# Attention in pairs of groups: exponential and mask product on 1024 columns

## The chip, the cores and the metric

The kernel runs on the 8 cores of one Trainium2 chip, each core with its own share of the queries and no exchange between cores. The metric is the device time in microseconds of the slowest core. One profiled execution gives the span of each core and the trace of the slowest, core 5; all rows here are of that core, and their times count from the start of its span.

## The reference

One layer of a hybrid block on x of shape (2, 4096, 2048). The part that matters here is the attention of branch B: an indexer scores all admissible keys for each query, the 256 best are kept, and 16 heads attend over those keys.

```
logits = einsum("bthd,bsd->bths", qib, k_idx).astype(f32) * IDX_DIM ** -0.5
score = einsum("bth,bths->bts", wib * IDX_HEADS ** -0.5, relu(logits))
_, sel = lax.top_k(where(adm, score, -inf), 256)
q_lat = einsum("bthd,chd->bthc", qb, w_uk)
att = einsum("bthc,btkc->bthk", q_lat, c_sel) * B_HEAD_DIM ** -0.5
p = softmax(where(valid, att, -inf))
o = einsum("bthc,chd->bthd", einsum("bthk,btkc->bthc", p, c_sel), w_uv)
```

Branch A mixes positions in blocks of 128 (a spatial gate: layer norm of v, a 128x128 product over positions for each of 8 channel groups, a bias, and a product with u). Gates, an output projection, a SwiGLU and a final norm follow.

## The kernel before, in words

Each core has 1024 queries (8 blocks of 128) and all 4096 keys of its batch entry. Every engine has a program written out by hand; the engines meet only through counting semaphores, and each engine runs its instructions strictly in the order of its program. The stages run one after the other: the norm and latents of all tokens, the projections and indexer scores with the choice of the keys (a mask `MT` of ones and zeros per block, turned so that keys lie on partitions), the attention, the merge of the branches, the output projection and the FFN.

**Attention.** Per head h there are 8 query blocks i, and block i looks at the first i + 1 segments of 512 keys. A (block, segment) is a *group*; there are 36 a head (`NH`), 576 in all (`NG`), numbered G, and n is the number within the head. Blocks end at n = 0, 2, 5, 9, 14, 20, 27, 35. For each group
- TensorE makes the logits, keys on partitions: four matmuls of 128 columns (`qk`, L698 to L709, the matmul is L708) into one of four PSUM banks, `ps[G % 4]`, three groups ahead (`AHEAD`, L255);
- ScalarE takes the exponential, 512 columns (L956), into `Es[G % 4]`;
- VectorE multiplies with the mask (L1199) into `PTs[G % 4]`;
- TensorE sums the values, four matmuls of 129 columns, the last column being the row sum (`pv`, L711 to L724, the matmul is L722), into bank 4 or 5 by block;
- where a block ends, VectorE normalises (`normalise`, L1130 to L1141: a reciprocal L1139, a product L1141). The first values of a block wait for the normalisation of the block before the last (`v_On`, L715), since it had the same bank.

**Woven in.** While head h is attended, TensorE makes the keys (two matmuls of 512 columns, L690) and values (eight of 128 columns, through the helper `mm_k`, L106) of head h + 1 in *half-chunks*, one behind each group, except at the groups n = 4, 9, 14 and 25 (`PAUSES`). Two halves are a *chunk*, 16 a head: halves at n = 0, 1 make the first, then 2, 3; 5, 6; 7, 8; 10, 11; 12, 13; 15, 16; 17, 18; 19, 20; 21, 22; 23, 24; 26, 27; and so on. Even chunks are copied out of PSUM by ScalarE (L943, L945), odd ones by VectorE (L1126, L1128). The 32 *pieces* of the spatial gate sit at n = 4, 14 and 25 of heads 0 to 10 (L669 to L675): four matmuls of 128 columns. VectorE centres their input ahead (`centre`, L1169), takes them out of PSUM in four rows (`take_piece`, L1178) and multiplies with u (`gate_piece`, L1189). Chunks and pieces take the banks 6 and 7 in turn, each after the emptying of the one before last (`bank`, L659).

**Order on the engines.** TensorE: `qk(G + 3)`, `pv(G)`, the half-chunk of G, the piece of G. ScalarE: the exponential of G, then the chunk that ended at G - 3. VectorE: the product of G, two rows of the piece of G - 3, the normalisation of a block ended at G - 2, the chunk that ended at G - 2, `centre` for G + 4, two rows of the piece of G - 2, the gate of the piece of G - 4. SyncE loads the queries of a head three heads ahead, turns the finished heads and moves the gate's tiles; the queue of GpSimd loads the projection weights.

Of the kernel before, what the change touches and what calls it, by code (L numbers as in the profile page):

```python
# [6 lines left out]
F32 = mybir.dt.float32  # L7
# [28 lines left out]
def build_program():  # L36
# [44 lines left out]
    ps = [st.enter_context(nc.psum_tensor("ps%d" % i, [128, 512], F32)) for i in range(8)]  # L81
    psb = [p[:].bitcast(BF16) for p in ps]
# [90 lines left out]
    Es = [V((173 + s) * KB, [512], BF16) for s in range(4)]  # L173
    PTs = [V((177 + s) * KB, [512], BF16) for s in range(4)]
# [80 lines left out]
    AHEAD = 3  # L255
# [276 lines left out]
    def pe_program():  # L532
# [165 lines left out]
        def qk(G):  # L698
# [5 lines left out]
            if G >= 4:  # L704
                pe.wait_ge(a_E, G - 3)
# [5 lines left out]
        def pv(G):  # L711
# [8 lines left out]
            pe.wait_ge(v_PT, G + 1)  # L720
            for k in range(4):
                last = pe.matmul(ps[4 + B % 2][:, 0:129], lhsT=PTs[G % 4][:, k * 128:(k + 1) * 128], rhs=Vaug[h % 2][:, 4 * sg + k, :],  # L722
                                 start=sg == 0 and k == 0, stop=sg == i and k == 3)
# [6 lines left out]
        for G in range(AHEAD):  # L730
            qk(G)
        for G in range(NG + 8):
            if G + AHEAD < NG:
                qk(G + AHEAD)
            if G < NG:
                pv(G)
            if half_at(G) is not None:
                half_chunk(half_at(G))
            if piece_at(G) is not None:
                piece(piece_at(G))  # L740

        pe.wait_ge(a_E, NG)
# [93 lines left out]
    def act_program():  # L836
# [114 lines left out]
        for G in range(NG + 11):  # L951
            if G < NG:
                act.wait_ge(p_QK, G + 1)
                if G >= 4:
                    act.wait_ge(v_PT, G - 3)
                act.activation(out=Es[G % 4], in_=ps[G % 4][:, :], func=AF.Exp, scale=SCALE).then_inc(a_E, 1)  # L956
            c = chunk_at(G - 3)
            if c is not None and c % 2 == 0:
                take_chunk(c)
# [36 lines left out]
    def dve_program():  # L996
# [195 lines left out]
        for G in range(NG + 8):  # L1192
            if G < NG:
                h, i, sg = group(G)
                o = 2 * i * (i + 1) + 4 * sg
                dve.wait_ge(a_E, G + 1)
                if G >= 4:
                    dve.wait_ge(p_PV, G - 3)
                dve.tensor_tensor(out=PTs[G % 4], in0=Es[G % 4], in1=MT[:, o:o + 4, :].rearrange("p a b -> p (a b)"), op=ALU.mult).then_inc(v_PT, 1)  # L1199
# [178 lines left out]
```

## Time and profile before

| what | us |
|---|---|
| median of 3 runs | 2821.55 (2818.54 to 2822.85) |
| profiled execution | 2820.66 |
| its span on core 5, the slowest | 2819.6 |
| spans of the 8 cores | 2812.5 to 2819.6 |
| attention, first logits to the first matmul of the merge | 1044.13 to 1554.14 |

Granted TensorE clock: 0.996 to 0.997 of full speed on every core. In the timeline a row gives the start, the time from the first start to the last end of so many merged instructions, the instruction, and in brackets the idle time of its engine before it and what ended that. A matmul's row is longer than its pace, since matmuls overlap. A window's row gives busy time and count of each engine, then the granted clock, the share of the DMA engines and their GB/s.

### The profile page before, as it was taken

How to read it: one execution, taken by the hardware profiler on the slowest of the kernel's cores; microseconds unless marked ns; L12 is line 12 of the kernel's file. 1: busy time of each engine (PE TensorE's matmuls, PEld its weight loads, DVE VectorE, ACT ScalarE, POOL GpSimd, SP SyncE). 2: the span in 40 equal slices, each digit the busy share in tenths (PEclk: the TensorE clock that was granted, in tenths of full speed). 3: DMA queues.
4: the chain of work that ended last, by engine and by line, in shares of the span. 5: the costliest groups of instructions: out<-in, count | busy, mean ns of one | idle time of the engine just before them, and what ended most of it. 6: DMA issues, size and time to landing. Idle time of an engine off the chain costs nothing.

```text
span 2819.6 us, 53229 instructions; the slowest of 8 cores (2812.5 to 2819.6 us)
## 1 busy us (share of the span) xinstructions
PE 2722.9 (97%) x18402; PEld 1411.9 (50%) x18402; DVE 1395.5 (49%) x2560; ACT 1122.7 (40%) x1992; POOL 165.3 (6%) x141
## 2 busy tenths in 40 slices
PE   3999999999999999999999999999999999999998
PEld 2554333333333458888888444444444444444443
DVE  3671476886886968888877223240121012112106
ACT  4771578777776137777788000030000000000002
POOL 1111000000000000000000000000000100000000
PEclk9999999999999999999999999999999999999999
DMA  8568176666566863433233999996837558582782
GB/s 202 186 174 151 34 113 104 118 117 117 118 102 120 155 151 55 84 75 65 44 85 40 187 168 167 144 138 82 105 46 78 72 75 105 60 98 41 83 109 120
DMA packets 345584, 301.89 MB, mean 107 GB/s; under 512 B 92912, under 2 KB 310000, under 8 KB 338032
## 3 DMA queue, kind: packets, MB, share of 16 engines
q0 software_dynamic: 215264, 147.43, 43.0%
q1 hardware_dynamic: 130064, 151.06, 19.6%
q8 instruction: 159, 2.61, 0.4%
q14 instruction: 97, 0.79, 0.1%
HBM read 383.49 MB, written 50.33 MB: 154 GB/s over the span
## 4 chain that ended last, share of the span: by engine, by line
PE 91%; DVE 3%; DMA 2%; issue 2%; ACT 2%; SPq 0%; DVEq 0%; POOL 0%; ACTq 0%; POOLq 0%
PE ps L106 51%; PE ps L612 15%; PE ps L722 5%; PE ps L708 4%; PE ps L563 4%; PE ps L690 4%; PE ps L609 2%; PE ps L626 2%; PE ps L644 2%; PE ps L540 1%; DVE arena L1087 1%; DMA arena<-w_in 1%; ACT arena L924 0%; ACT arena L956 0%; DMA arena<-arena 0%
## 5 line engine op out<-in xcount | busy, mean ns | idle before, releaser
L106 PE MATMUL ps<-arena 128*128 128x512 bf16 (+1 forms) x8256 | 1498.3, 339 | 10.2 <-DVE arena L1267 4.5
L106 PEld LDWEIGHTS ps<-arena 128*128 128x128 bf16 x8256 | 732.2, 98 | 745.3 <-issue 16.0
L612 PE MATMUL ps<-arena 128*128 128x512 bf16 x2048 | 462.4, 380 | 1.3 <-ACT arena L902 1.2
L1087 DVE TENSOR_SCALAR_CACHE_REDUCE arena<-arena 128x512 bf16<-128x512 f32 (+7 forms) x160 | 418.0, 2613 | 53.1 <-DMA arena<-arena 34.3
L924 ACT ACTIVATE arena<-ps,arena 128x512 bf16<-128x512 f32 x576 | 361.4, 692 | 147.5 <-PE ps L626 121.9
L956 ACT ACTIVATE arena<-ps 128x512 bf16<-128x512 f32 x576 | 338.5, 598 | 101.6 <-PE ps L708 73.4
L977 ACT ACTIVATE arena<-ps 128x512 f32<-128x512 f32 x88 | 52.5, 597 | 795.5 <-PE ps L106 795.5
L1267 DVE TENSOR_TENSOR arena<-ps,arena 128x512 bf16<-128x512 f32 x88 | 60.9, 692 | 540.7 <-PE ps L106 540.7
L612 PEld LDWEIGHTS ps<-arena 128*128 128x128 bf16 x2048 | 190.6, 98 | 245.4 <-issue 33.1
L1199 DVE TENSOR_TENSOR arena<-arena 128x512 bf16<-128x512 bf16 x576 | 233.1, 419 | 63.4 <-ACT arena L956 42.8
L722 PE MATMUL ps<-arena 128*128 128x129 bf16 x2304 | 229.6, 221 | 11.4 <-DVE arena L1199 9.6
L708 PE MATMUL ps<-arena 128*128 128x128 bf16 x2304 | 222.5, 219 | 0.0
L708 PEld LDWEIGHTS ps<-arena 128*128 128x128 bf16 x2304 | 163.1, 98 | 57.5 <-issue 1.1
L722 PEld LDWEIGHTS ps<-arena 128*128 128x128 bf16 x2304 | 154.7, 98 | 19.6 <-issue 16.9
L1278 DVE TENSOR_TENSOR arena<-ps,arena 128x512 f32<-128x512 f32 x96 | 66.4, 692 | 186.2 <-PE ps L106 186.2
L690 PE MATMUL ps<-arena 128*128 128x512 bf16 x512 | 150.9, 380 | 1.5
L971 ACT ACTIVATE arena<-arena 128x2048 bf16<-128x2048 f32 x8 | 15.3, 1911 | 318.2 <-DVE arena L1235 296.4
L609 PE MATMUL ps<-arena 128*128 128x512 bf16 x512 | 122.4, 390 | 8.1 <-DVE arena L1062 6.2
L563 PE MATMUL ps<-arena 128*128 128x512 bf16 x512 | 117.5, 383 | 0.0
L626 PE MATMUL ps<-arena 64*128 64x512 bf16 x576 | 93.4, 381 | 3.7 <-DVE arena L1046 2.1
L609 PEld LDWEIGHTS ps<-arena 128*128 128x128 bf16 x512 | 47.6, 100 | 73.3 <-issue 25.6
L1017 DVE SCALAR_TENSOR_TENSOR arena<-arena 128x2048 bf16<-128x2048 f32 x32 | 77.8, 2432 | 5.4 <-DVE arena L1013 5.2
(133 smaller groups left out, 1514.9 us busy)
## 6 DMA issues: line engine op xcount, KB each, us to landing
arena<-w_in POOLq DMA_DIRECT2D x22, 2048.0 KB, 23.2
arena<-x_all SPq DMA_DIRECT2D x38, 1024.0 KB, 5.7
arena<-w_ff_gate POOLq DMA_DIRECT2D x22, 1024.0 KB, 15.8
arena<-w_ff_up POOLq DMA_DIRECT2D x22, 1024.0 KB, 20.3
arena<-w_ff_down POOLq DMA_DIRECT2D x12, 1536.0 KB, 22.3
g_s<-arena SPq DMA_DIRECT2D x64, 256.0 KB, 4.3
arena<-g_s SPq DMA_DIRECT2D x64, 256.0 KB, 9.4
v_s<-arena SPq DMA_DIRECT2D x32, 256.0 KB, 3.1
```

Source lines behind the costliest of these rows:

```text
L106: last = pe.matmul(out, lhsT=lhsT(kc), rhs=rhs(kc), start=kc == 0, stop=kc == n - 1)
L563: last = pe.matmul(ps[2 + k % 4][:, :], lhsT=xg[k // 4 % 2][:, kc, k % 4 * 128:(k % 4 + 1) * 128], rhs=Wk[:, kc, 0:512], start=kc == 0, st ...
L609: mm = pe.matmul(ps[6 + u % 2][:, :], lhsT=xnT[:, kc, T * 128:(T + 1) * 128], rhs=WF[u // 8 % 2][:, kc, :], start=kc == 0, stop=kc == 15)
L612: mm = pe.matmul(ps[6 + u % 2][:, :], lhsT=WF[u // 8 % 2][:, kc, c * 128:(c + 1) * 128], rhs=xnT[:, kc, th * 512:(th + 1) * 512], start=kc ...
L626: pe.matmul(ps[N % 4][:, :], lhsT=qx[rows, 8 * i + g, :], rhs=kx[rows, sg * 512:(sg + 1) * 512], start=True, stop=True).then_inc(p_L, 1)
L690: last = pe.matmul(b[:, :], lhsT=wuk_s[s][:, cc, cs], rhs=cT[:, cc, e * 512:(e + 1) * 512], start=cc == 0, stop=cc == 3)
L708: last = pe.matmul(ps[G % 4][:, k * 128:(k + 1) * 128], lhsT=KT[h % 2][:, kt * 128:(kt + 1) * 128], rhs=qT[h % 4][:, i * 128:(i + 1) * 128 ...
L722: last = pe.matmul(ps[4 + B % 2][:, 0:129], lhsT=PTs[G % 4][:, k * 128:(k + 1) * 128], rhs=Vaug[h % 2][:, 4 * sg + k, :], start=sg == 0 an ...
L924: act.activation(out=Rs[N % 8], in_=ps[N % 4][:, :], func=AF.Relu, scale=absw[i % 2][:, item(n)[2]:item(n)[2] + 1]).then_inc(a_R, 1)
L956: act.activation(out=Es[G % 4], in_=ps[G % 4][:, :], func=AF.Exp, scale=SCALE).then_inc(a_E, 1)
L1087: dve.tensor_scalar(out=Mtm[:, 0:nk], in0=sc[:, 0:nk], scalar1=mid[:, c], scalar2=0.0, op0=ALU.is_gt, op1=ALU.add, accum_out=cnt[:, cc]).t ...
L1199: dve.tensor_tensor(out=PTs[G % 4], in0=Es[G % 4], in1=MT[:, o:o + 4, :].rearrange("p a b -> p (a b)"), op=ALU.mult).then_inc(v_PT, 1)
```

## The change

The four logits banks become two double banks of 1024 columns, and the four buffers of exponentials and of products two each of 1024. Groups are worked in *pairs* P (groups 2P and 2P + 1, 288 in all). ScalarE takes one exponential over a double bank when both groups' logits are there; VectorE makes one product over a pair; the semaphores `a_E` and `v_PT` count pairs. TensorE makes the logits of pair P + 2, then for each of the two groups of pair P the values, the half-chunk and the piece. ScalarE copies out the chunks that ended in pair P - 2 behind the exponential of pair P. On VectorE, ahead of the product of pair P stand the four rows of a piece of pair P - 2 and the normalisation of a head's first block, if it ended in pair P - 2; behind it the other normalisations and the chunks of pair P - 2, the gate of a piece of pair P - 3, and `centre` for pair P + 1. Matmuls, transfers and mask are the same.

```diff
@@ -78,8 +78,10 @@
     st = ExitStack()
     arena = st.enter_context(nc.sbuf_tensor("arena", [128, ARENA // 4], F32))
     identb = st.enter_context(nc.sbuf_tensor("identb", [128, 128], BF16))
-    ps = [st.enter_context(nc.psum_tensor("ps%d" % i, [128, 512], F32)) for i in range(8)]
-    psb = [p[:].bitcast(BF16) for p in ps]
+    ps2 = [st.enter_context(nc.psum_tensor("ps%d%d" % (2 * i, 2 * i + 1), [128, 1024], F32)) for i in range(2)]
+    ps = [ps2[i // 2][:, i % 2 * 512:(i % 2 + 1) * 512] for i in range(4)] + \
+         [st.enter_context(nc.psum_tensor("ps%d" % i, [128, 512], F32))[:, :] for i in range(4, 8)]
+    psb = [p.bitcast(BF16) for p in ps]
 
     def V(off, shape, dt):
         n = int(np.prod(shape)) * (4 if dt == F32 else 2)
@@ -170,8 +172,8 @@
     KT = [V((96 + 8 * s) * KB, [4096], BF16) for s in range(2)]
     qT = [V((112 + 2 * s) * KB, [1024], BF16) for s in range(4)]
     Vaug = [V(156 * KB + s * 8256, [32, 129], BF16) for s in range(2)]
-    Es = [V((173 + s) * KB, [512], BF16) for s in range(4)]
-    PTs = [V((177 + s) * KB, [512], BF16) for s in range(4)]
+    Es = [V((173 + 2 * s) * KB, [1024], BF16) for s in range(2)]
+    PTs = [V((177 + 2 * s) * KB, [1024], BF16) for s in range(2)]
     On8 = [V(a * KB, [8, 128], BF16) for a in (50, 182, 184)]
     wuk_s = [V((188 + 2 * s) * KB, [4, 256], BF16) for s in range(2)]
     wuv_s = [V((192 + 2 * s) * KB, [4, 256], BF16) for s in range(2)]
@@ -252,7 +254,7 @@
 
     HG = [(i, sg) for i in range(8) for sg in range(i + 1)]
     NH, NG = len(HG), 16 * len(HG)
-    AHEAD = 3
+    NP = NG // 2
 
     def group(G):
         h, n = divmod(G, NH)
@@ -701,8 +703,8 @@
                 pe.wait_ge(a_pj if sg % 2 == 0 else v_pj, 8 * h + sg // 2 + 1)
             if G % NH == 0:
                 pe.wait_ge(d_qT[h % 4], 16 * (h // 4 + 1))
-            if G >= 4:
-                pe.wait_ge(a_E, G - 3)
+            if G >= 4 and G % 2 == 0:
+                pe.wait_ge(a_E, G // 2 - 1)
             for k in range(4):
                 kt = 4 * sg + k
                 last = pe.matmul(ps[G % 4][:, k * 128:(k + 1) * 128], lhsT=KT[h % 2][:, kt * 128:(kt + 1) * 128], rhs=qT[h % 4][:, i * 128:(i + 1) * 128], start=True, stop=True)
@@ -717,9 +719,10 @@
                 pe.wait_ge(a_pj if sg % 2 == 0 else v_pj, 8 * h + 4 + sg // 2 + 1)
             if G == NH:
                 pe.wait_ge(v_ones, 3)
-            pe.wait_ge(v_PT, G + 1)
+            if G % 2 == 0:
+                pe.wait_ge(v_PT, G // 2 + 1)
             for k in range(4):
-                last = pe.matmul(ps[4 + B % 2][:, 0:129], lhsT=PTs[G % 4][:, k * 128:(k + 1) * 128], rhs=Vaug[h % 2][:, 4 * sg + k, :],
+                last = pe.matmul(ps[4 + B % 2][:, 0:129], lhsT=PTs[G // 2 % 2][:, (G % 2 * 4 + k) * 128:(G % 2 * 4 + k + 1) * 128], rhs=Vaug[h % 2][:, 4 * sg + k, :],
                                  start=sg == 0 and k == 0, stop=sg == i and k == 3)
             last.then_inc(p_PV, 1)
 
@@ -727,19 +730,20 @@
         row_sums(1)
         for f in range(32):
             half_chunk(f)
-        for G in range(AHEAD):
+        for G in range(4):
             qk(G)
-        for G in range(NG + 8):
-            if G + AHEAD < NG:
-                qk(G + AHEAD)
-            if G < NG:
+        for P in range(NP):
+            if P + 2 < NP:
+                qk(2 * P + 4)
+                qk(2 * P + 5)
+            for G in (2 * P, 2 * P + 1):
                 pv(G)
-            if half_at(G) is not None:
-                half_chunk(half_at(G))
-            if piece_at(G) is not None:
-                piece(piece_at(G))
-
-        pe.wait_ge(a_E, NG)
+                if half_at(G) is not None:
+                    half_chunk(half_at(G))
+                if piece_at(G) is not None:
+                    piece(piece_at(G))
+
+        pe.wait_ge(a_E, NP)
         pe.wait_ge(v_On, 128)
         pe.wait_ge(v_sv, 32)
         pe.wait_ge(d_ya, 16)
@@ -948,15 +952,16 @@
             if c % 2 == 0:
                 take_chunk(c)
         act.wait_ge(d_mt, 128)
-        for G in range(NG + 11):
-            if G < NG:
-                act.wait_ge(p_QK, G + 1)
-                if G >= 4:
-                    act.wait_ge(v_PT, G - 3)
-                act.activation(out=Es[G % 4], in_=ps[G % 4][:, :], func=AF.Exp, scale=SCALE).then_inc(a_E, 1)
-            c = chunk_at(G - 3)
-            if c is not None and c % 2 == 0:
-                take_chunk(c)
+        for P in range(NP + 2):
+            if P < NP:
+                act.wait_ge(p_QK, 2 * P + 2)
+                if P >= 2:
+                    act.wait_ge(v_PT, P - 1)
+                act.activation(out=Es[P % 2], in_=ps2[P % 2][:, :], func=AF.Exp, scale=SCALE).then_inc(a_E, 1)
+            for G in (2 * P - 4, 2 * P - 3):
+                c = chunk_at(G)
+                if c is not None and c % 2 == 0:
+                    take_chunk(c)
 
         def root2(T):
             act.wait_ge(v_ms, 32 + T + 1)
@@ -1189,29 +1194,35 @@
             dve.tensor_tensor(out=ysl, in0=svt, in1=ysl, op=ALU.mult).then_inc(v_ya, 1)
         dve.wait_ge(d_mt, 128)
         dve.memset(Vaug[1][:, :, 128:129], 1.0).then_inc(v_ones, 1)
-        for G in range(NG + 8):
-            if G < NG:
-                h, i, sg = group(G)
-                o = 2 * i * (i + 1) + 4 * sg
-                dve.wait_ge(a_E, G + 1)
-                if G >= 4:
-                    dve.wait_ge(p_PV, G - 3)
-                dve.tensor_tensor(out=PTs[G % 4], in0=Es[G % 4], in1=MT[:, o:o + 4, :].rearrange("p a b -> p (a b)"), op=ALU.mult).then_inc(v_PT, 1)
-            if piece_at(G - 3) is not None:
-                take_piece(piece_at(G - 3), 2)
-                take_piece(piece_at(G - 3), 3)
-            if block_ended(G - 2) is not None:
-                normalise(block_ended(G - 2))
-            c = chunk_at(G - 2)
-            if c is not None and c % 2:
-                take_chunk(c)
-            if piece_at(G + 4) is not None:
-                centre(piece_at(G + 4))
-            if piece_at(G - 2) is not None:
-                take_piece(piece_at(G - 2), 0)
-                take_piece(piece_at(G - 2), 1)
-            if piece_at(G - 4) is not None:
-                gate_piece(piece_at(G - 4))
+        def first_of_head(B):
+            return B is not None and B % 8 == 0
+
+        for P in range(NP + 3):
+            done, older = (2 * P - 4, 2 * P - 3), (2 * P - 6, 2 * P - 5)
+            for G in done:
+                if piece_at(G) is not None:
+                    for c4 in range(4):
+                        take_piece(piece_at(G), c4)
+                if first_of_head(block_ended(G)):
+                    normalise(block_ended(G))
+            if P < NP:
+                o = 8 * (P % (NH // 2))
+                dve.wait_ge(a_E, P + 1)
+                if P >= 2:
+                    dve.wait_ge(p_PV, 2 * P - 2)
+                dve.tensor_tensor(out=PTs[P % 2], in0=Es[P % 2], in1=MT[:, o:o + 8, :].rearrange("p a b -> p (a b)"), op=ALU.mult).then_inc(v_PT, 1)
+            for G in done:
+                if block_ended(G) is not None and not first_of_head(block_ended(G)):
+                    normalise(block_ended(G))
+                c = chunk_at(G)
+                if c is not None and c % 2:
+                    take_chunk(c)
+            for G in older:
+                if piece_at(G) is not None:
+                    gate_piece(piece_at(G))
+            for G in (2 * P + 2, 2 * P + 3):
+                if piece_at(G) is not None:
+                    centre(piece_at(G))
 
         for u in range(32):
             n, th = u // 2, u % 2
```

## Rows read from the trace of the kernel before

**Rows 1.** The page: busy times, and the chain that ended last by engine.

```profile
PE 2722.9 (97%) x18402; PEld 1411.9 (50%) x18402; DVE 1395.5 (49%) x2560; ACT 1122.7 (40%) x1992; POOL 165.3 (6%) x141
...
PE 91%; DVE 3%; DMA 2%; issue 2%; ACT 2%; SPq 0%; DVEq 0%; POOL 0%; ACTq 0%; POOLq 0%
```

**Rows 2.** Windows: busy times of the engines in stretches of the attention stage.

```profile
core 5: us, PE busy (x) PEld busy (x) DVE busy (x) ACT busy (x) POOL busy (x), PEclk, DMA share, GB/s
1469.21:1499.75 30.54, 30.54 (x452) 26.76 (x450) 22.54 (x61) 25.08 (x45) 0.00 (x0) 1.00 0.06 11
...
1245.82:1278.49 32.67, 31.98 (x464) 27.52 (x462) 27.86 (x79) 25.20 (x44) 0.00 (x0) 1.00 0.34 83
1530.29:1554.14 23.85, 18.68 (x279) 16.13 (x277) 17.48 (x54) 18.03 (x34) 4.59 (x4) 1.00 1.06 121
1044.13:1554.14 510.01, 494.87 (x7139) 427.28 (x7137) 413.09 (x1148) 397.57 (x697) 13.54 (x16) 1.00 0.36 68
```

**Rows 3.** Timeline, heads with pieces: start, length, instruction, [idle before it, releaser].

```profile
1272.99 0.40 PE L722 MATMUL ps<-arena 128*128 128x129 bf16 x4 [0.34 <-DVE arena L1199]
...
1287.53 0.42 DVE L1199 TENSOR_TENSOR arena<-arena 128x512 bf16<-128x512 bf16 x1
...
1288.09 0.40 PE L722 MATMUL ps<-arena 128*128 128x129 bf16 x4 [0.22 <-DVE arena L1199]
...
1293.13 0.60 DVE L1178 SCALAR_TENSOR_TENSOR arena<-ps,arena 128x128 f32<-128x128 f32 x2
...
1293.88 0.59 PE L690 MATMUL ps<-arena 128*128 128x512 bf16 x2
...
1294.31 0.39 PE L708 MATMUL ps<-arena 128*128 128x128 bf16 x4
```

**Rows 4.** Groups of instructions by line and shape: durations by width.

```profile
L956 ACT ACTIVATE arena<-ps 128x512 bf16<-128x512 f32 x576 | 338.5, 598 | 101.6 <-PE ps L708 73.4
...
L1199 DVE TENSOR_TENSOR arena<-arena 128x512 bf16<-128x512 bf16 x576 | 233.1, 419 | 63.4 <-ACT arena L956 42.8
...
L845 ACT COPY arena<-ps x32: 991/1012/1013, 39.3 to 213.6; 128x1024 bf16<-128x1024 bf16 x32
...
L1095 DVE TENSOR_SCALAR arena<-arena x8: 486/1420/2354, 356.4 to 1014.9; 128x512 bf16<-128x512 f32 x1, 128x1024 bf16<-128x1024 f32 x1, 128x1536 bf16<-128x1536 f32 x1, 128x2048 bf16<-128x2048 f32 x1
```

**Rows 5.** Timeline, attention: who follows whom, and by how much.

```profile
1245.39 0.43 DVE L1199 TENSOR_TENSOR arena<-arena 128x512 bf16<-128x512 bf16 x1
...
1245.73 0.16 DVE L1139 RECIPROCAL arena<-ps 128x1 f32<-128x1 f32 x1
...
1246.00 0.35 DVE L1141 TENSOR_SCALAR arena<-ps,arena 128x128 bf16<-128x128 f32 x1
...
1246.27 0.68 DVE L1128 CAST arena<-ps 128x512 bf16<-128x512 f32 x1
...
1292.11 0.39 PE L708 MATMUL ps<-arena 128*128 128x128 bf16 x4
...
1292.64 0.60 ACT L956 ACTIVATE arena<-ps 128x512 bf16<-128x512 f32 x1 [0.29 <-PE ps L708]
...
1436.48 0.60 ACT L956 ACTIVATE arena<-ps 128x512 bf16<-128x512 f32 x1 [0.31 <-PE ps L708]
...
1437.25 0.43 DVE L1199 TENSOR_TENSOR arena<-arena 128x512 bf16<-128x512 bf16 x1 [0.48 <-ACT arena L956]
...
1437.31 0.61 PE L106 MATMUL ps<-arena 128*128 128x128 bf16 x8
...
1437.76 0.39 PE L708 MATMUL ps<-arena 128*128 128x128 bf16 x4
```

**Rows 6.** Timeline at the start of attention, and windows there (granted clock after PE).

```profile
1044.60 1.28 ACT L956 ACT_TABLE_LOAD   x1 [0.73 <-PE ps L708]
...
1047.16 0.40 PE L722 MATMUL ps<-arena 128*128 128x129 bf16 x4 [1.98 <-DVE arena L1199]
...
core 5: us, PE busy (x), PEclk, DMA share, GB/s
...
1048.00:1051.00 3.00, 3.00 (x20) 0.50 1.06 347
```

**Rows 7.** Timeline, last head: exponentials one behind the other.

```profile
1539.06 2.71 ACT L956 ACTIVATE arena<-ps 128x512 bf16<-128x512 f32 x5 [0.27 <-PE ps L708]
```

## The prediction

> **What bounds the kernel now.** I read the page first: TensorE is busy for 97% of the span and 91% of the chain that ended last is its own work [rows 1]. So time can only come out of waits of TensorE, or go into new ones. Next the stage table: attention runs from 1044.13 to 1554.14, 510.0 us, and what the change touches lies inside it [rows 2]. A head without pieces of the spatial gate (heads 11 to 14) takes 30.54 us with TensorE busy for all of them; a head with three pieces (heads 0 to 9; head 10 has two) takes 32.67 us [rows 2]. A matmul of 128 columns is paced at 0.45 / 8 = 0.0565 us [rows 5], so the 12 of three pieces are worth 0.68 us, and the other 2.13 - 0.68 = 1.45 us are waits. The timeline shows them: the values matmuls L722 stand for a product of VectorE that comes late behind piece work (at 1272.99 and 1288.09), and a chunk at 1293.88 waits for the bank of a piece [rows 3]. Over ten such heads, with 0.95 for head 10 (no third piece), that is 15.4 us. The last head makes no chunks: TensorE is busy 18.68 of 23.85 us, and ScalarE sets its pace [rows 2]. These 15.4 us and a part of the last head are all that can be won.
>
> **The change, part by part.**
>
> *Instructions.* 576 exponentials of 0.598 us become 288 of 1024 columns; 576 products of 0.419 become 288 [rows 4]. For the longer exponential the nearest row is the 1024-column copy out of PSUM, 1.01 us; with the 0.01 by which an exponential exceeds a copy at 512 columns I take 1.02. The upper end is twice 0.598, 1.20, the lower the copy's shortest, 0.99. VectorE's L1095 goes from 0.486 us at 512 columns to 2.354 at 4096 (the last of its eight widths), 0.521 ns a column [rows 4]; 0.419 + 512 x 0.521 ns gives 0.69 for the product, at most 0.84. So 0.17 us of ScalarE and 0.15 of VectorE go per pair, 50 and 43 us in all, beside TensorE's work. They are worth nothing by themselves.
> The Trainium skill ("ScalarE: Activation LUTs", What ACT_TABLE_LOAD costs) prices an activation with immediate operands at 186 ns and 0.833 ns an element, so 1.04 us here, an estimate from that page. By it each wait below would be 0.02 us longer and the sum 1.2 us higher.
>
> *Time to a pair's product.* Now a pair must be whole before its exponential starts. I count from s, the moment when TensorE starts the logits of a pair. The eight matmuls start over 0.40 us and the last takes 0.22; ScalarE starts 0.14 later, as in [rows 5], where four matmuls begin at 1292.11 (to 1292.50) and the exponential at 1292.64. So it starts at s + 0.76 and ends at 1.78. VectorE starts 0.17 after an exponential (1437.08 to 1437.25 [rows 5]): product from 1.95 to 2.64. What follows the product on VectorE's queue also follows it in time: the reciprocal begins 0.09 before the product's end, a normalisation ends 0.53 after it, and an eviction behind that 1.13 after it (1245.39 to 1246.95 [rows 5]); an eviction with no normalisation ahead ends 0.69 - 0.09 = 0.60 after it. TensorE resumes 0.14 to 0.15 after VectorE (1287.95 to 1288.09, 1293.73 to 1293.88 [rows 3]). So a waiting TensorE is released at s + 3.32 by a normalisation, at 3.39 by an eviction, and at 3.92 by an eviction behind a normalisation.
> The values of the same pair come at s + 1.81 + 1.81 + 0.45 = 4.07, 1.3 us after the product (2.78 with its release). Four gate rows of a piece, now taken ahead of the product, cost some 1.1 us (two take 0.60 [rows 3]), so the old waits of L722 should go: -15.4, at worst none of it.
>
> *What is queued behind the product.* Evictions on VectorE and all normalisations but a head's first now stand behind the product of two pairs later. A TensorE step without waits is 0.45 (logits), 0.23 (values), a half-chunk (0.43 for keys, 0.45 for values: 1293.88 to 1294.31 and 1437.31 to 1437.76 [rows 3, 5]), 0.23, a half-chunk: 1.77 to 1.81. Banks 6 and 7 go in turn to chunks and pieces, so each waits for the emptying of the one before last. With n the group within the head I find five places where TensorE comes too early, times again from s:
> (a) n = 1: the head's second block needs the normalisation of the last block of the head before. TensorE is there at 1.81 + 0.45 + 0.23 + 0.43 = 2.92, released at 3.32: 0.40 us, heads 1 to 14.
> (b) n = 5, after a piece at n = 4: it needs the bank of the chunk made at n = 2, 3, whose eviction stands behind a product and a normalisation. There at 1.77 + 0.45 + 3 x 0.23 = 2.91, released at 3.92: 1.01, heads 0 to 10.
> (c) n = 15, after the piece at n = 14: same, without the normalisation: 2.91 against 3.39, 0.48, heads 0 to 10.
> (d) n = 21: bank of the chunk of n = 17, 18: 1.79 + 0.45 + 0.23 + 0.45 + 0.23 = 3.15 against 3.39, 0.24, heads 0 to 14.
> (e) the third piece, n = 25: 3.17 against 3.39, 0.22, heads 0 to 9.
> All other evictions and normalisations I followed come in time, the nearest by some 0.1 us. Sum: 14 x 0.40 + 11 x 1.01 + 11 x 0.48 + 15 x 0.24 + 10 x 0.22 = 5.6 + 11.1 + 5.3 + 3.6 + 2.2 = 27.8 us. In the kernel before none of (a) to (e) costs more than some hundredths, since an eviction follows a product of one group and the logits run three groups ahead: heads 11 to 14 have no wait at all [rows 2].
> Bounds: with 1.20 and 0.84 each of these 61 waits is 0.33 longer, 20 us more; with 0.99 and 0.68 some 0.04 shorter, 2 us less. I take the values nearest to rows.
>
> *Start.* The table load waits for two groups of logits instead of one (0.23 later than 1044.60), and exponential and product are 0.42 and 0.27 longer, so the first values begin 0.97 after 1047.16 less the 0.45 of logits done meanwhile [rows 6]: +0.5. Behind the present wait of 2 us the granted clock shows 0.50 (1.2 GHz) for 3 us [rows 6]; I leave that as it is, between 0 and +2.
>
> *Last head.* Exponentials follow each other at (2.71 - 0.60) / 4 = 0.53 us [rows 7], 1.06 a pair; the longer one takes 1.02 and overlaps its neighbour by 0.05. That is some 0.1 x 18 = 1.8 less, with 0.3 for the longer last product given back: -1.5, between -3 and +1 (waits like (a) are longer where no half-chunks lie between).
>
> *Queues.* SP and POOL issue the same transfers, each on the counters of before, in blocks of a head or more; nothing is moved past them. The mask and sums of a row do not change.
>
> **Sum.** -15.4 + 27.8 + 0.5 - 1.5 = +11.4 us. The profiled execution took 2820.66 us (span 2819.6), 0.9 less than the median of the three runs, 2821.55. On the median: 2833.
>
> **Rivals.**
> *Faster.* The time to a product is so much shorter that (a) to (e) don't bite, and only the gain stays: 2821.55 - 15.4 - 1.5 + 0.5 = 2805. At 0.2 us shorter, (a) to (e) are 1.4 us in a head with pieces, as much as before; from there it decides, and all five vanish only at 1.0 shorter. For it: VectorE is relieved of 43 us, and the waits of L722 are VectorE's. Against it: the chain has five links, all from rows, and the order on VectorE's queue is fixed. The Trainium skill ("VectorE: DVE Perf Modes", the section on the TRN2 errata) says that instructions reading SBUF pay a fixed latency each, so that one large tile pays once; the product's 0.419 us at 512 columns against 0.69 is in line with it. By that rule the change wins.
> *No change.* The product links are 0.1 to 0.2 shorter, or a wait such as (b) falls in the shadow of another: 2816 to 2827.
> *Much slower.* The exponential over two banks runs at the old rate per column (1.20), and the product too: 2833 + 20 = 2853. Against it: the 1024-column copy.
> *It doesn't do what it says*: if ScalarE or VectorE were the bound, halving instructions would give time; heads 11 to 14 with TensorE busy throughout exclude that.
>
> **How the numbers follow.** Forecast (some +6 to +20 us) 0.70, much slower 0.05, no change 0.12, faster 0.13. A measurement here tells about 0.2%, 5.6 us, from no change. The forecast's own bounds are 2826 (each wait 0.1 us shorter) to 2842 (0.1 to 0.15 longer); the range 2810 to 2846 takes in the case of no change and leaves out most of the faster and the much slower one. Faster 0.13, same 0.12, slower 0.75.
>
> **What would show it.** Right: exponentials of 1.02 and products of 0.69 us; heads with pieces of some 33.6 us, heads 11 to 14 of 31.2 in place of 30.54; waits of TensorE at the chunks (L690 and the helper's L106) once or more per head, the longest 1 us at n = 5, and 0.4 at the head's second block, released by VectorE's evictions and normalisations; hardly any wait for a product. Wrong: heads 11 to 14 still at 30.54 (then (a) and (d) are wrong), or heads with pieces below 32 (then (b) and (c) are); or waits for the product that go on, which would add to the time.

## The result, and the profile after

The changed kernel is slower: median 2840.48 us (five runs) against 2820.42 of the kernel before on the same chip, ratio 1.0069 [1.0053, 1.0085]. On a second chip the same kernel gave 1.0053 [1.0038, 1.0068], and on a third, in one execution, 2830.67 beside 2816.29, the median of the kernel before there. Ratios leave out executions in which cores ran at a lower clock, and where such cores touch an experiment's median or profile, the length of attention is compared in place of the time. The profiled execution took 2840.48 us; core 7, the slowest, spans 2839.4, and the others 2823.0 to 2838.8.

The page of the kernel after (core 7): busy times by engine, the chain that ended last, and the groups that the change touches. Columns of a group: busy us, mean ns of one, then the idle time ahead of it and what ended most of it.

```profile
PE 2727.3 (96%) x18402; PEld 1411.1 (50%) x18402; DVE 1369.7 (48%) x2272; ACT 1079.4 (38%) x1704; POOL 165.3 (6%) x141
...
PE 86%; DVE 3%; ACT 3%; issue 3%; DMA 3%; another core or an unknown queue 2%; SPq 0%; DVEq 0%; ACTq 0%; POOL 0%; POOLq 0%
...
L960 ACT ACTIVATE arena<-ps 128x1024 bf16<-128x1024 f32 x288 | 294.4, 1024 | 142.5 <-PE ps L710 139.6
...
L1213 DVE TENSOR_TENSOR arena<-arena 128x1024 bf16<-128x1024 bf16 x288 | 197.6, 689 | 111.8 <-ACT arena L960 106.6
L725 PE MATMUL ps<-arena 128*128 128x129 bf16 x2304 | 225.9, 221 | 7.3 <-DVE arena L1146 5.3
...
L692 PE MATMUL ps<-arena 128*128 128x512 bf16 x512 | 150.9, 380 | 13.1 <-DVE arena L1131 12.9
```

ScalarE and VectorE have less to do than before: the exponential is busy for 294.4 us in place of 338.5, the product for 197.6 in place of 233.1 [rows 4]. TensorE's share of the chain that ended last falls from 91% [rows 1] to 86%, and its idle time, span less busy time, rises from 96.7 us (core 5 before) to 112.1 (core 7). The waits of TensorE during attention, as total us, count and longest:

```profile
PE ps L692 <- DVE arena L1131: 12.9, 22, 1.0
PE ps L725 <- DVE arena L1146: 5.3, 16, 0.8
PE ps L710 <- ACT arena L960: 2.1, 1, 2.1
PE ps L675 <- issue: 1.8, 10, 0.3
PE ps L725 <- DVE arena L1213: 1.7, 5, 0.8
```

The old waits for a product (now L1213) have all but gone; in their place stand 22 waits of a chunk (L692) for VectorE's eviction (L1131), 16 of the values (L725) for a normalisation (L1146; 14 are (a), two lie in the last head), ten at a piece (L675). Such a row counts only the gap in TensorE's record. Matmuls are drawn longer than their pace, so the delay from start to start is longer (1.01 for a gap of 0.84 below), and a delay of 0.24 leaves no gap at all.

Windows of the kernel after, answering to [rows 2]: a head with three pieces, a head without, and attention as a whole.

```profile
1212.64:1246.31 33.67, 32.01 (x464) 27.39 (x462) 26.40 (x61) 22.37 (x26) 1.49 (x2) 1.00 0.49 96
1451.38:1482.56 31.18, 30.86 (x451) 26.70 (x449) 20.31 (x42) 22.25 (x26) 0.00 (x0) 1.00 0.42 131
...
1038.85:1562.12 523.27, 495.91 (x7139) 425.75 (x7137) 386.59 (x860) 354.31 (x409) 13.51 (x16) 1.00 0.33 66
```

A head with pieces takes 33.67 instead of 32.67, a head without 31.18 instead of 30.54, attention 523.27 instead of 510.01. TensorE's clock is full in all three.

One of the new waits, (b), link by link, then the ends of the four others. Timeline of the kernel after:

```profile
1212.96 0.35 DVE L1146 TENSOR_SCALAR arena<-ps,arena 128x128 bf16<-128x128 f32 x1
...
1213.46 0.40 PE L725 MATMUL ps<-arena 128*128 128x129 bf16 x4 [0.25 <-DVE arena L1146]
...
1214.12 0.61 PE L710 MATMUL ps<-arena 128*128 128x128 bf16 x8
...
1214.89 1.02 ACT L960 ACTIVATE arena<-ps 128x1024 bf16<-128x1024 f32 x1
...
1216.08 0.69 DVE L1213 TENSOR_TENSOR arena<-arena 128x1024 bf16<-128x1024 bf16 x1 [0.58 <-ACT arena L960]
...
1216.69 0.16 DVE L1144 RECIPROCAL arena<-ps 128x1 f32<-128x1 f32 x1
...
1216.81 0.40 PE L725 MATMUL ps<-arena 128*128 128x129 bf16 x4
...
1216.96 0.35 DVE L1146 TENSOR_SCALAR arena<-ps,arena 128x128 bf16<-128x128 f32 x1
1217.22 0.68 DVE L1131 CAST arena<-ps 128x512 bf16<-128x512 f32 x1
...
1218.05 0.59 PE L692 MATMUL ps<-arena 128*128 128x512 bf16 x2 [0.84 <-DVE arena L1131]
...
1201.66 0.69 DVE L1133 CAST arena<-ps 128x512 bf16<-128x512 f32 x1
...
1202.03 0.40 PE L725 MATMUL ps<-arena 128*128 128x129 bf16 x4
...
1202.60 0.38 PE L675 MATMUL ps<-arena 128*128 128x128 bf16 x4 [0.17 <-issue]
```

Take s = 1214.12, the start of the logits of the pair whose product the eviction stands behind. The exponential starts at s + 0.77, the product at s + 1.96, the normalisation at s + 2.84, the eviction at s + 3.10, and TensorE, ready at 1216.81 + 0.23 = 1217.04, starts its chunk at s + 3.93: 1.01 us lost. The first two rows are (a), the last three (e). Counted as start-to-start delay beyond the pace, a head with pieces (from 1246) loses 0.41, 1.01, 0.49, 0.24 and 0.34 at (a) to (e); a head without loses 0.41 and 0.24.

**Where 2840 comes from.** The starts of each head's first values matmul split the two profiles. Each column of differences is after less before on the same core; the first core is the one that was shown before.

| stretch | forecast | core 5 | core 0 |
|---|---|---|---|
| span's start to first logits | 0 | -5.35 | -5.58 |
| first logits to first values | +0.5 | +0.92 | +0.91 |
| head 0 | +0.50 | +0.49 | +0.50 |
| heads 1 to 9 | +8.1 | +8.76 | +9.45 |
| head 10 | +1.18 | +1.55 | +1.54 |
| heads 11 to 14 | +2.56 | +2.58 | +2.58 |
| last head | -1.5 | -1.50 | -0.28 |
| first logits to last values | +11.3 | +12.74 | +14.68 |
| last values to the end | 0 | +8.57 | +1.34 |
| span | | +15.96 | +10.44 |

(The first row is code that was not changed; it differs from one execution to the next: in three later profiles the first logits of the core read stand at 1040.5, 1041.4 and 1041.5.) From the first to the last values matmul attention takes 517.4 to 518.1 us on the eight cores, against 502.2 to 505.7 before. So two things made the time: the queue behind the product, as forecast, and something behind the attention, on some cores only, that was not. From core 5 before to core 7 after, the slowest of each execution, the span grew by 19.7 us: -5.3 ahead of the first logits, +13.3 to the last values, +11.7 behind them.

That second loss, on core 7: waits of VectorE and of TensorE behind the attention, then the timeline, then windows (stretch, us, busy times of PE, PEld, DVE, ACT, POOL, the granted clock, share of DMA, GB/s).

```profile
DVE arena L1246 <- DMA arena<-x_all: 23.4, 3, 13.9
...
PE ps L108 <- DVE arena L1246: 6.6, 2, 5.4
```

```profile
1856.93 1.89 DVE L1246 TENSOR_TENSOR arena<-ps,arena 128x512 f32<-128x512 f32 x3 [13.88 <-DMA arena<-x_all]
...
1884.37 1.91 ACT L976 ACTIVATE arena<-arena 128x2048 bf16<-128x2048 f32 x1 [18.47 <-DMA arena<-arena]
...
1886.65 0.69 DVE L1246 TENSOR_TENSOR arena<-ps,arena 128x512 f32<-128x512 f32 x1
...
1887.49 2.72 PE L108 MATMUL ps<-arena 128*128 128x512 bf16 x6 [5.39 <-DVE arena L1246]
```

```profile
1887.49:1890.49 3.00, 3.00 (x8) 1.05 (x9) 2.97 (x4) 2.00 (x2) 0.00 (x0) 0.50 0.01 5
1890.49:1893.49 3.00, 3.00 (x9) 1.05 (x8) 2.90 (x4) 0.20 (x1) 0.00 (x0) 0.52 0.86 164
1893.49:1896.49 3.00, 3.00 (x16) 1.34 (x15) 0.81 (x3) 2.00 (x2) 0.00 (x0) 1.00 0.62 120
```

The last four residual loads (x_all, issued by SP at L442) wait for the last quarter of the output weights, which lands 60 us after its issue here (47 to 56 on die 0, 32 to 57 before). They land at 1856.77 to 1876.79, that is 296 to 316 us after the last values, and the first transpose behind them (L445) takes 19 us, where those from the third on take 4. VectorE's residual add (L1246) and ScalarE's square (L976) wait for these, and TensorE for VectorE: 6.6 us in two waits. After the longer of them the granted clock is 0.50 (1.2 GHz) for 6 us, in which 17 matmuls start; the next 3 us have 16, so 17 are worth 3.2 us and 2.8 are lost. Together 9.4 of the 10 to 12 us by which this core's tail (1278.5) exceeds that of the cores without loss (1266.5 to 1268.2). In this execution all four cores of die 1 lose so (1274.3 to 1278.5), and none of die 0.

### The profile page after: what moved, and what is told of

Same layout as the page of the kernel before. It is cut to its first block, busy times and chain, and to the rows that moved or that the text cites. A ratio compares the mean times of both kernels' runs of the same rounds, so it can differ in the third digit from the quotient of the medians.

```text
span 2839.4 us, 50931 instructions; the slowest of 8 cores (2823.0 to 2839.4 us)
## 1 busy us (share of the span) xinstructions
PE 2727.3 (96%) x18402; PEld 1411.1 (50%) x18402; DVE 1369.7 (48%) x2272; ACT 1079.4 (38%) x1704; POOL 165.3 (6%) x141
## 4 chain that ended last, share of the span: by engine, by line
PE 86%; DVE 3%; ACT 3%; issue 3%; DMA 3%; another core or an unknown queue 2%; SPq 0%; DVEq 0%; ACTq 0%; POOL 0%; POOLq 0%
PE ps L108 48%; PE ps L614 16%; PE ps L565 4%; PE ps L725 4%; PE ps L710 3%; PE ps L692 3%; PE ps L628 3%; PE ps L611 2%; PE ps L646 2%; ACT arena L960 1%; PE ps L542 1%; DMA arena<-arena 1%; DVE arena L1092 1%; DMA arena<-w_in 1%
## 5 line engine op out<-in xcount | busy, mean ns | idle before, releaser
L108 PE MATMUL ps<-arena 128*128 128x512 bf16 (+1 forms) x8256 | 1503.1, 340 | 17.0 <-DVE arena L1246 6.6
L108 PEld LDWEIGHTS ps<-arena 128*128 128x128 bf16 x8256 | 732.8, 98 | 758.0 <-issue 32.0
L960 ACT ACTIVATE arena<-ps 128x1024 bf16<-128x1024 f32 x288 | 294.4, 1024 | 142.5 <-PE ps L710 139.6
L1213 DVE TENSOR_TENSOR arena<-arena 128x1024 bf16<-128x1024 bf16 x288 | 197.6, 689 | 111.8 <-ACT arena L960 106.6
L725 PE MATMUL ps<-arena 128*128 128x129 bf16 x2304 | 225.9, 221 | 7.3 <-DVE arena L1146 5.3
L725 PEld LDWEIGHTS ps<-arena 128*128 128x128 bf16 x2304 | 159.5, 98 | 41.0 <-issue 16.0
L710 PE MATMUL ps<-arena 128*128 128x128 bf16 x2304 | 176.0, 219 | 2.9 <-ACT arena L960 2.1
L692 PE MATMUL ps<-arena 128*128 128x512 bf16 x512 | 150.9, 380 | 13.1 <-DVE arena L1131 12.9
L976 ACT ACTIVATE arena<-arena 128x2048 bf16<-128x2048 f32 x8 | 15.3, 1908 | 328.3 <-DVE arena L1246 303.2
```

Of the source, the lines that this page charges most:

```text
L108: last = pe.matmul(out, lhsT=lhsT(kc), rhs=rhs(kc), start=kc == 0, stop=kc == n - 1)
L692: last = pe.matmul(b[:, :], lhsT=wuk_s[s][:, cc, cs], rhs=cT[:, cc, e * 512:(e + 1) * 512], start=cc == 0, stop=cc == 3)
L710: last = pe.matmul(ps[G % 4][:, k * 128:(k + 1) * 128], lhsT=KT[h % 2][:, kt * 128:(kt + 1) * 128], rhs=qT[h % 4][:, i * 128:(i + 1) * 128 ...
L725: last = pe.matmul(ps[4 + B % 2][:, 0:129], lhsT=PTs[G // 2 % 2][:, (G % 2 * 4 + k) * 128:(G % 2 * 4 + k + 1) * 128], rhs=Vaug[h % 2][:, 4 ...
L960: act.activation(out=Es[P % 2], in_=ps2[P % 2][:, :], func=AF.Exp, scale=SCALE).then_inc(a_E, 1)
L1213: dve.tensor_tensor(out=PTs[P % 2], in0=Es[P % 2], in1=MT[:, o:o + 8, :].rearrange("p a b -> p (a b)"), op=ALU.mult).then_inc(v_PT, 1)
```

## The experiments

The theory: VectorE's queue is in order, the product now comes once for two groups and later after its logits, and what stands behind it (evictions, normalisations) releases TensorE too late. The rivals: the longer instructions themselves; or something outside of attention. Since the tail scatters, attention is compared by its length from the first to the last values matmul, over eight cores.

**All normalisations and VectorE's evictions ahead of the product.**

```diff
             for G in done:
                 if piece_at(G) is not None:
                     for c4 in range(4):
                         take_piece(piece_at(G), c4)
-                if first_of_head(block_ended(G)):
+                if block_ended(G) is not None:
                     normalise(block_ended(G))
+                c = chunk_at(G)
+                if c is not None and c % 2:
+                    take_chunk(c)
             if P < NP:
...
-            for G in done:
-                if block_ended(G) is not None and not first_of_head(block_ended(G)):
-                    normalise(block_ended(G))
-                c = chunk_at(G)
-                if c is not None and c % 2:
-                    take_chunk(c)
```

> All normalisations and VectorE's evictions of the pair before the last stand ahead of the product instead of behind it. Theory (the new waits are time behind the product on VectorE's queue): the five waits (a) to (e), 27.8 us, go; some 3 us of lateness of the product behind pieces come back. Heads 11 to 14 take 30.54 us again, heads with pieces some 31.5, attention some 25 us less than with the change, the whole 2813 to 2818 us, faster than before by 0.1 to 0.3%. Rival (pairs cost what they cost because TensorE must wait for a longer exponential): no change, 2840.

2805.32 us, ratio to the kernel before 0.9957 [0.9943, 0.9971]: faster than both kernels. Attention 490.4 to 492.1, about 26 less than the changed kernel and 12 less than the kernel before; 1266.5 to 1266.7 us behind it on every core. TensorE's waits in attention and its two kinds of heads:

```profile
PE ps L725 <- DVE arena L1216: 2.2, 8, 0.6
PE ps L710 <- ACT arena L960: 2.1, 1, 2.1
PE ps L108 <- DVE arena L1146: 1.3, 1, 1.3
...
```

```profile
1204.04:1235.76 31.72, 31.66 (x464) 27.41 (x461) 26.22 (x62) 22.34 (x26) 1.48 (x2) 1.00 0.48 102
1424.79:1455.34 30.55, 30.55 (x451) 26.77 (x449) 20.50 (x44) 22.25 (x26) 0.00 (x0) 1.00 0.48 149
```

Heads without pieces have no wait again, and the waits for evictions and normalisations within the heads are gone (L108's stands at the end of attention, as before). Exponential, product, banks and matmuls are those of the change, so the longer instructions by themselves cost nothing: the order behind the product does. The time is 8 us and more below the 2813 to 2818 expected: these were counted from 2840, which held the loss behind the attention.

The 12 us that this order wins on the kernel before lie in the heads with pieces (mostly 31.5 to 32.0 in place of 32.67) and the last head (20.0 in place of 21.2 on core 0 before); heads without pieces have nothing to win. The kernel before was not run with the work of its pieces, its evictions and its normalisations ahead of the product, so how much of the gain needs pairs is not shown.

**Only the normalisations ahead.** The first of those edits, without the move of the chunks.

> Only the normalisations stand ahead of the product; the evictions stay behind it. Theory: (a) goes (14 x 0.40), (b) falls from 1.01 to 0.48 (eviction right behind the product), (c), (d), (e) stay: 11.4 us less than with the change, some 2829 us; heads 11 to 14 take 30.78 us. Rival (longer exponential): no change, 2840.

2819.62 us, 1.0007 [0.9997, 1.0017]; attention 504.9 to 506.7, some 12 less than the change, where 11.4 were expected. (The 2829 expected had the loss behind the attention in it; here that part takes 1266.5 to 1268.2 on every core.) (a) is gone, (b) fell to 0.48 to 0.53, (c), (d) and (e) stayed at 0.48, 0.24 and 0.34. The waits in the trace (core 3) say the same: the 22 waits of a chunk cost 7.5 us in place of 12.9, those of the values for a normalisation 0.6 in place of 5.3.

```profile
PE ps L692 <- DVE arena L1131: 7.5, 22, 0.6
...
PE ps L725 <- DVE arena L1146: 0.6, 1, 0.6
```

So an eviction behind a normalisation behind a product is a chain whose links can be taken off one by one.

**Only the evictions ahead.** The move of the chunks alone.

> Only VectorE's evictions stand ahead of the product; the normalisations stay behind it. Theory (time behind the product on VectorE's queue): (b) to (e) go, but at the head's second block the product now comes behind the eviction of the head's last chunk, so its normalisation ends later: the eviction ends 2.69 us after the logits began, the product 3.30, the normalisation 3.9, TensorE is released at 4.05 where it comes at 2.92: (a) grows from 0.40 to 1.1 us in 14 heads. Attention 15.7 us above that of the kernel with all of it ahead (491), 506 to 508 us; the whole some 2820. Rival (waits simply add, so (a) stays 0.40): attention 497 us.

The runs behind the ratio, 1.0054 [1.0026, 1.0082], go from 2825.77 to 2846.55 us, too wide to read the time; the attention is 511.1 to 512.8, 6 less than the change. (b) to (e) are gone and (a) grew to 1.13, as the theory had it; but the length lies 3 to 7 us above what it gave: some 5 us behind (a) the values wait once more, 0.33 in a head with pieces and 0.55 in one without, which the expectation had left out. In the timeline, n = 1 of a head:

```profile
1209.58 0.69 DVE L1133 CAST arena<-ps 128x512 bf16<-128x512 f32 x1 [1.24 <-PE ps L108]
...
1210.18 0.68 DVE L1216 TENSOR_TENSOR arena<-arena 128x1024 bf16<-128x1024 bf16 x1
...
1211.05 0.35 DVE L1146 TENSOR_SCALAR arena<-ps,arena 128x128 bf16<-128x128 f32 x1
...
1211.55 0.40 PE L725 MATMUL ps<-arena 128*128 128x129 bf16 x4 [0.97 <-DVE arena L1146]
```

The eviction now delays the product, and the normalisation behind the product comes even later. The two half-measures save 12 and 6 us, both together 26: one left-over wait takes up part of what the other edit frees.

**The exponential in two halves of 512.** ScalarE starts on the first group without waiting for the second; the product stays at 1024.

```diff
-                act.wait_ge(p_QK, 2 * P + 2)
+                act.wait_ge(p_QK, 2 * P + 1)
...
-                act.activation(out=Es[P % 2], in_=ps2[P % 2][:, :], func=AF.Exp, scale=SCALE).then_inc(a_E, 1)
+                act.activation(out=Es[P % 2][:, 0:512], in_=ps2[P % 2][:, 0:512], func=AF.Exp, scale=SCALE)
+                act.wait_ge(p_QK, 2 * P + 2)
+                act.activation(out=Es[P % 2][:, 512:1024], in_=ps2[P % 2][:, 512:1024], func=AF.Exp, scale=SCALE).then_inc(a_E, 1)
```

> The exponential in two halves of 512 columns, the first as soon as the first group's logits are there; products, double banks and orders stay. Theory (time from logits to the product's end): the product comes 0.42 us earlier, so (a), (d), (e) go, (b) falls to 0.59, (c) to some 0.06: 21 us less than with the change, some 2820 us, though ScalarE has 50 us more to do. Rival (fixed cost per instruction decides): slower than the change, above 2840.

A miss. Attention is 513.0 to 514.9, 3 to 4 less, not some 20. (Its median is 2854.14, ratio 1.0088 [1.0054, 1.0122]; the scatter of its runs, 2828 to 2881, is too wide to read more from.) Timeline of core 4:

```profile
1211.64 0.61 PE L710 MATMUL ps<-arena 128*128 128x128 bf16 x8
...
1211.89 0.59 ACT L947 CAST arena<-ps 128x512 bf16<-128x512 f32 x1 [0.86 <-PE ps L692]
...
1212.37 0.60 ACT L960 ACTIVATE arena<-ps 128x512 bf16<-128x512 f32 x1
...
1212.86 0.60 ACT L962 ACTIVATE arena<-ps 128x512 bf16<-128x512 f32 x1
...
1213.64 0.69 DVE L1215 TENSOR_TENSOR arena<-arena 128x1024 bf16<-128x1024 bf16 x1 [0.63 <-ACT arena L962]
...
1217.82 0.61 PE L710 MATMUL ps<-arena 128*128 128x128 bf16 x8
...
1218.35 0.60 ACT L960 ACTIVATE arena<-ps 128x512 bf16<-128x512 f32 x1 [0.21 <-PE ps L710]
...
1218.85 0.59 ACT L962 ACTIVATE arena<-ps 128x512 bf16<-128x512 f32 x1
...
1219.61 0.69 DVE L1215 TENSOR_TENSOR arena<-arena 128x1024 bf16<-128x1024 bf16 x1 [0.49 <-ACT arena L962]
```

With the logits at s = 1217.82 the halves start at s + 0.53 and s + 1.03, and the product at s + 1.79 instead of 1.96. The first half starts 0.24 us sooner than the whole did, and both together take 1.09 us in place of 1.02, the second being held up by the first: the pair's end moves by 0.17 us, not by the 0.42 that the expectation took. (d) and (e) became 0.16 shorter (0.08 and 0.18). (a), (b) and (c) did not fall (0.46, 1.05 and 0.52); at (b) ScalarE started its halves late, behind a chunk copy (1211.89), with the product 2.00 after s = 1211.64. So this run shows little of what an earlier product would be worth; the three reorderings show the cause.

**The late loads: issued earlier.** SP issues the last four residual loads when the merge ends (the counter on which the last output weights are issued), no longer when these weights have landed.

```diff
-        sp.wait_ge(d_WO[3], 16)
+        sp.wait_ge(p_mx, 64)
```

> In the changed kernel the last loads of the residual wait for the merge's matmuls (count 64) and no longer for the landing of the last output weights. Theory (some 8 us of the time lie behind the attention, where on some cores these loads land late): the cores that lose 7 to 11 us behind the attention lose them no more, 2830 to 2833 us. Rival (the loads only share the bandwidth with the weights, which then come later): no gain, 2838 us or more, with a wait of TensorE for the output weights. Attention itself stays at some 521.5 us.

2846.26 us, 1.0102 [1.0088, 1.0116], worse than the change. The loads landed 294 to 298 us after the last values on every core, up to 18 us sooner than in the change's profile, but the output weights then took 46 to 73, and three cores lost 14 to 15 us (tails of 1282 to 1283) and a fourth 5. On core 1, one wait:

```profile
PE ps L108 <- DMA arena<-w_out: 13.1, 1, 13.1
```

The theory of simply late issue fell, and the rival came true: with the loads in flight beside them the weights took up to 73 us, where they had taken at most 60, so SP's wait on the weights protects them.

**The late loads: FFN weights held back.** GpSimd's queue loads the first FFN weights only when the last output weights have landed.

```diff
             for _ in range(npan):
                 s = pidx % 2
+                if pidx == 0:
+                    pool.wait_ge(d_WO[3], 16)
```

> In the changed kernel the first FFN weights are asked for only when the last output weights have landed. Theory (behind the attention the output weights land late because they share the bandwidth with the FFN's first weights; the last residual loads wait for them): the weights land some 10 us earlier, no core loses anything behind the attention, 2828 to 2831 us. Rival (they are late by the load of the other cores alone): unchanged, 2836 to 2840 us. Attention itself stays.

Undecided. In the profile the weights took 31 to 52 us, and seven cores have tails of 1266.5 to 1268.2. The eighth, core 0, lost in another place: the last of its six transposes (L445) took 21.9 us, and TensorE stood for 14.6 us in one wait, so its tail is 1284.7.

```profile
PE ps L789 <- ACT arena L987: 14.6, 1, 14.6
```

Cores 0 and 1 had also come to the attention 13 us and more behind the others, and core 1 has no such loss. The other timed runs went from 2832.18 to 2847.97 (ratio 1.0064 [1.0040, 1.0087]), the highest from one core.

**The change again, on two other chips.**

> The changed kernel once more, beside the others on this chip. Attention 517 to 518 us on every core, as in its first profile. Theory A (the 7 to 11 us lost behind the attention on some cores belong to this kernel): the slowest core again loses them, 1.0069 times the time before. Theory B (they belonged to that chip or hour): no core loses over 3 us there, and the ratio is 1.004 to 1.005.

1.0053 [1.0038, 1.0068], from runs of 2832.35 to 2837.64. Attention is 517.2 to 518.1 again; six cores have tails of 1266.5 to 1268.2, cores 0 and 7 1268.8 and 1269.6. Hardly any loss behind attention in this execution (2835.47); the others were not profiled, and in two of them single cores span 2836.3 and 2836.5 at a mean granted clock of 0.994, which in the first profile core 5 shows, one of those with the loss.

> The changed kernel unchanged, to see on 8 more cores what decides the late landing of the last output weights. Theory: the four cores of a die take the bandwidth from each other when they issue this load together; where the four issues of a die lie within 1 us the load takes 57 us and more on all four, the last residual load lands later than 309 us after the end of attention, and these cores lose 6 to 11 us; where they are spread over 4 us and more at least one core lands in under 52 us and at most one of the four loses more than 3 us. Rival: the landing goes with the longer attention or the changed kernel as such; then cores lose whatever the spread. Both expect the attention 517 to 518 us long.

2830.67 against 2816.29: +14.4, about the cost of attention alone (its length is 516.1 to 518.4). The four issues of a die, each counted from its own core's start, lie 4.7 and 4.6 us apart, the weights took 45 to 56 us, and no tail is above 1269.2. So the longer attention alone is not enough to bring the late loads about. In the first profile of the change the four cores of die 1 issued this load within 0.7 us of each other, took 58 to 60 us and all lost; before, those cores lay 7 us apart. That fits cores in step, but it is one die in one execution, and the starts of the cores against each other are not on record: argued, not shown.

**The faster order again, on another chip.**

> Normalisations and VectorE's evictions of pair P - 2 ahead of the product of pair P, again, on whatever chip this is. If this order is what the changed kernel lacked, the time is 0.994 to 0.997 of the kernel before as it was, with attention 490 to 492 us long on every core. On the late loads: theory (cores of a die in step) expects losses behind the attention here too where the four issues of a die lie within 1 us, and 1266 to 1269 us behind the attention elsewhere; the rival (the changed kernel's longer attention as such) expects 1266 to 1269 us on every core whatever the spread.

2805.89 us, 0.9961 [0.9944, 0.9978]; attention 490.4 to 494.6 (six cores up to 492.1, as expected, two at 493.5 and 494.6) and tails of 1266.5 to 1268.0 on all cores. The first result holds. Here too no four issues lay within 1 us, so on the late loads this run tells nothing apart.

## Why the prediction was right, and where it was off

**Right, by its steps.** 2833 was forecast and 2840 came, inside the range. That is in part luck: 11.7 us behind the attention had not been forecast, and 5.3 us by which unchanged code happened to be shorter took back some of them. What the steps inside attention gave is not luck. The durations: 1.02 and 0.69 us forecast, 1.024 and 0.689 measured. The Trainium skill ("ScalarE: Activation LUTs", What ACT_TABLE_LOAD costs) would have given 1.04; the copy's row, 1.01 and 0.01 more, was nearer. The chain from s came out within 0.01: product 1.96 for 1.95, release at (b) 3.93 for 3.92. (a) 0.41 for 0.40, (b) 1.01 for 1.01, (c) 0.48 to 0.49 for 0.48, (d) 0.24 for 0.24; heads with pieces 33.67 for 33.6, without 31.18 for 31.2. The old waits for products went, as forecast. That these waits are the cause, and that they come from the place behind the product, is shown by the three reorderings.

**Sizes that were off, inside attention.** (e): 0.34 for 0.22. TensorE starts 0.25 after the eviction's end (1202.35 to 1202.60), where the sum had taken the 0.14 to 0.15 of other places; the profile puts the rest down to issue. Ten times 0.12 is 1.2 us. (a) of head 10 was 0.78, not 0.40. The start and the last head were set at -1.0 together and gave +0.6 on core 0: the longer way to the first values cost 0.92, and the last head saved 0.28. In the last head the values wait twice for a normalisation, 0.84 and 0.94 from start to start (as gaps, core 7):

```profile
PE ps L725 <- DVE arena L1146: 1.5, 2, 0.8
```

Such waits stood in the bounds of that term and at nothing in its middle; with the normalisations ahead of the product they are gone, and the last head takes 20.0 us in place of 20.9. Waits for products were there before, 2.1 us on core 0, and are 1.7 now. On core 5 the last head did save 1.50, but core 5 had been 1.2 us longer there than cores 0 and 7 (22.15 against 20.96): the base was taken from a core with delays of its own. These add 1.2, 0.4 and 1.6 us, and bring the forecast's 11.3 to 14.5 of the 14.7 measured on core 0.

**The step that missed.** "SP and POOL issue the same transfers ... nothing is moved past them", and so nothing was set behind attention. That the queues keep their order is true; that the tail stays as it was is not. In the first profile it is 8.6 us longer on core 5 and 11.7 on the slowest core than on the slowest before, by late landings, waits, and the lower clock behind them. It does not have to come with the new order: the same kernel ran almost without it on two other chips. Whether the new order makes it likelier, and what brings it about, stays open.

**The rivals.** The faster one needed the waits (a) to (e) to vanish, by a product 1.0 us earlier. They did not, but moving the work ahead of the product, not the product itself, did it: 2805. The rule drawn on there (the Trainium skill, "VectorE: DVE Perf Modes", the section on the TRN2 errata: a fixed latency per instruction, so fewer and larger ones pay less) agrees with the trace, in that the product's busy time fell from 233.1 [rows 4] to 197.6 us; VectorE was not the bound, and the time went up. The much slower one fell with 1.024 and 0.689. No change fell with the interval of the ratio, 1.0053 to 1.0085. That halving the instructions would give time, as with ScalarE or VectorE the bound, fell with the time itself: both had less to do, and the kernel was slower.

## What to carry to other kernels

Fusing two steps into one longer instruction saves its engine time, but everything behind it in that engine's queue comes later: list what the bound engine waits for behind the instruction, and move that ahead of it, all of it, as half of the move gave less than half of the gain. Reckon each such wait from the start of the producer's chain; the sum came out to hundredths of a microsecond wherever the rows came from the same spot. And read the kernel's tail on every core of more than one execution before it is called unchanged.

## What the runs showed of the hardware that was not expected

A wait of 5.39 us of TensorE is followed by 6 us at half the granted clock (0.50 and 0.52, then 1.00), so it costs 2.8 us on top. A transfer of 2 MB of weights into each core took from 30 to 60 us in the same place of the program, and up to 73 with 4 MB of other loads beside it. A transpose by DMA took 19.3 us when issued with loads still in flight; those from the third on took 4.3.
